# Turning the embedding stage's normalised tile by DMA instead of on TensorE, in a decoder trunk on eight cores

### Which function is being tuned?

```python
def _rmsnorm(x, g):
    xf = x.astype(jnp.float32)
    return xf * lax.rsqrt(jnp.mean(xf * xf, axis=-1, keepdims=True) + EPS) * g.astype(jnp.float32)
...
    xn2 = _rmsnorm(h, norm_ffn)
    h = h + (jax.nn.silu(xn2 @ w_ffn_gate.astype(f32)) * (xn2 @ w_ffn_up.astype(f32))) @ w_ffn_down.astype(f32)

    gate = jax.nn.sigmoid(_rmsnorm(h, norm_ple) @ w_ple_gate.astype(f32))
    h = h + gate * (p_l.astype(f32) @ w_ple_proj.astype(f32))
    return h, s_new, buf_new
...
    y = _rmsnorm(h, norm_final).astype(x.dtype)
```

### Which lines change?

The tile's eight transposes on TensorE and the copy out of PSUM go. VectorE now scales the tile and multiplies it by the norm's weights in one instruction, in the tokens-on-partitions layout (the weights are loaded once, broadcast over the partitions, as `gple`), and writes `xn3`; SyncE then issues a transposing DMA from `xn3` to `xn3T`. ScalarE keeps the square and loses the scaling. The sample path is as it was.

```diff
+    gple = at("gple", 103424, [128, D], F32)
...
+        def turn_x3(i):
+
+            e.wait_ge(*W("xn3", i))
+            if i >= 2:
+                e.wait_ge(*W("pg_ps", i - 2, 1))
+            e.dma_start_transpose(out=xn3T[:, i % 2, :, :], in_=xn3[i % 2][:]).then_inc(*Dm("x_in%d" % (i % 2), "x3", i))
...
+        load_hd(0)
+        load_hd(1)
+        e.dma_start(out=gple[:], in_=nple.partition_broadcast(128)).then_inc(*Dm("gple"))
+        load_hd(2)
+        load_hd(3)
+        turn_x3(0)
+        turn_x3(1)
         for i in range(15):
             e.wait_ge(*W("y", i))
             e.dma_start(out=yp[tok(i), :], in_=yb[:, i % 3, :]).then_inc(*Dm("y_out%d" % (i % 3), i))
             if i + 4 < NT:
                 load_hd(i + 4)
+            if i + 2 < 16:
+                turn_x3(i + 2)
...
-        def turn3(i):
-            pk = tbank(("x3T", i), "xn3T", i)
-            e.wait_ge(*W("xn3", i))
-            for k in range(8):
-                ins = e.transpose(out=pk[:, k * 128:(k + 1) * 128], in_=xn3[i % 2][:, 128 * k:128 * k + 128], identity=ident_b[:])
-            ins.then_inc(*N("x3T_ps", i))
...
-            e.wait_ge(*W("xn3T", i))
+            e.wait_ge(*W("x_in%d" % (i % 2), "x3", i))
...
-            a(x, hd[i % 4][:r, :], AF.Copy, ss[:r, 2, i:i + 1]).then_inc(*N("xn3", i))
...
-        def x3_turned(i):
+        def h2_norm(i):
+
+            e.wait_ge(*W("rs2", i))
+            e.wait_ge(*W("ss2", i))
+            e.wait_ge(*W("h2", i, 1))
...
+            e.scalar_tensor_tensor(out=xn3[i % 2][:], in0=hd[i % 4][:], scalar=ss[:, 2, i:i + 1], in1=gple[:], op0=ALU.mult, op1=ALU.mult).then_inc(*N("xn3", i))
...
         for i in range(15):
+            if i:
+                h2_norm(i - 1)
             h2(i, 0)
...
             h2(i, 1)
-            if i:
-                x3_turned(i - 1)
...
         scaled_S(2, xn3T[:, 0, :, :TS]).then_inc(*N("xn3T", 16))
+        h2_norm(15)
         gated(14, (0,))
         gated(14, (1,))
-        x3_turned(15)
         h3(14)
```

More of the change, by code:

```diff
@@ L136, in build_once @@
     convp = din("convp", [128, 4 * 4 * 8])
-    nfin = din("nfin", [1, D])
+    nfin = din("nfin", [1, D]); nple = din("nple", [1, D])
     yp = dout("yp", [2048, D]); ys = dout("ys", [128, 8 * TS])
@@ L474, in load_hd @@
             e.dma_start(out=hd[i % 4][:, 0:512] if i == 16 else hd[i % 4][:], in_=h1sT if i == 16 else h1s[tok(i), :]).then_inc(*Dm("hd_in%d" % (i % 4), i))
-        for i in range(4):
-            load_hd(i)
+        def turn_x3(i):
[10 more added lines that the diff above has]
+        turn_x3(1)
         for i in range(15):
@@ L1217, in pe @@
             down(i, 1)
-            if i:
-                turn3(i - 1)
         down(15, 0)
@@ L1222, in pe @@
         down_S()
-        turn3(14)
         down(15, 1)
@@ L1228, in pe @@
         gate_half(14, 1)
-        turn3(15)
         gates_S()
@@ L1280, in sq_S @@
                 e.wait_ge(*W("h2", 16, 1))
-                e.wait_ge(*W("x3T_ps", 14))
+                e.wait_ge(*W("x_in0", "x3", 14))
             else:
@@ L1632, in h2_norm @@
             if i >= 2:
-                e.wait_ge(*W("x3T_ps", i - 2))
+                e.wait_ge(*W("x_in%d" % (i % 2), "x3", i - 2))
             a(x, hd[i % 4][:r, :], AF.Square, accum_out=ss[:r, 2, i:i + 1]).then_inc(*N("ss2", i))
-            e.wait_ge(*W("rs2", i))
-            e.wait_ge(*W("ss2", i))
-            a(x, hd[i % 4][:r, :], AF.Copy, ss[:r, 2, i:i + 1]).then_inc(*N("xn3", i))
         def gate(i, halves=(0, 1)):
@@ L2120, in h2 @@
             e.tensor_tensor(out=hd[i % 4][:r, sl], in0=hd[i % 4][:r, sl], in1=B.at(("dn", i, half))[:r, :], op=ALU.add).then_inc(*N("h2", i, half))
-        def x3_turned(i):
[L2123 to L2128, removed]
+        def h2_norm(i):
+            e.wait_ge(*W("rs2", i))
+            e.wait_ge(*W("ss2", i))
+            e.wait_ge(*W("h2", i, 1))
+            if i == 0:
+                e.wait_ge(*W("gple"))
+            e.scalar_tensor_tensor(out=xn3[i % 2][:], in0=hd[i % 4][:], scalar=ss[:, 2, i:i + 1], in1=gple[:], op0=ALU.mult, op1=ALU.mult).then_inc(*N("xn3", i))
         def gated(i, halves=(0, 1)):
@@ L2162, in dve @@
         h_ = hd[0][:, 0:512]
+        h2_norm(14)
         h2(15, 0)
@@ L2168, in dve @@
         e.tensor_tensor(out=h_, in0=h_, in1=B.at(("dn", 16, 0))[:], op=ALU.add).then_inc(*N("h2", 16, 1))
-        x3_turned(14)
         out_y(13)
@@ L2263 @@
     shared = dict(convp=cwp, w_in=f(w_in[0]), w_out=f(w_out[0]), wg=f(w_ffn_gate[0]), wu=f(w_ffn_up[0]), wd=f(w_ffn_down[0]),
-                  wpg=f(w_ple_gate[0]), wpp=f(w_ple_proj[0]), vecs=vecs, convw=cw, nfin=f(norm_final).reshape(1, D))
+                  wpg=f(w_ple_gate[0]), wpp=f(w_ple_proj[0]), vecs=vecs, convw=cw, nfin=f(norm_final).reshape(1, D), nple=f(norm_ple).reshape(1, D))
     in_maps = []
```

### Where does the old version spend its time?

How to read it: one execution, slowest core, us unless ns; L and a number is a source line. 1 busy time by engine, 2 the same in 40 slices (tenths; PEclk the granted TensorE clock), 3 DMA queues, 4 the chain that set the end, 5 groups by cost and what they waited for, 6 DMA issues and landing times.

```text
span 937.3 us, 17021 instructions; the slowest of 8 cores (931.0 to 937.3 us)
## 1 busy us (share of the span) xinstructions
PE 889.8 (95%) x5791; PEld 461.2 (49%) x5791; DVE 435.7 (46%) x670; ACT 384.0 (41%) x679; POOL 164.1 (18%) x289
## 2 busy tenths in 40 slices
PE   3999989999898999999999999999999999999996
PEld 1444445445444544444674654646454444444463
DVE  3365587386645655589312221122113444444445
ACT  2574766594566446554321111211122233333323
POOL 5412203101300221323020000100011122121111
PEclk9999999999999999999999999999999999999998
DMA  9955638405746583952179960230630231331311
GB/s 185 157 150 129 109 75 243 145 9 140 208 54 134 164 235 111 172 161 80 57 104 172 152 91 1 36 55 1 90 101 25 73 96 57 87 97 48 96 60 57
DMA packets 70124, 98.81 MB, mean 105 GB/s; under 512 B 4363, under 2 KB 53131, under 8 KB 70025
## 3 DMA queue, kind: packets, MB, share of 16 engines
q1 hardware_dynamic: 40409, 68.33, 25.3%
q0 software_dynamic: 29632, 29.40, 22.3%
HBM read 100.83 MB, written 27.13 MB: 137 GB/s over the span
## 4 chain that ended last, share of the span: by engine, by line
PE 79%; DVE 7%; issue 5%; ACT 4%; DMA 3%; POOL 1%; SPq 0%; DVEq 0%; ACTq 0%; POOLq 0%
PE pg L872 32%; PE pg L1155 16%; PE pg L728 9%; PE pg L1181 6%; PE pg L845 4%; PE pg L726 2%; PE pg L760 2%; DMA x2s<-x2st 2%; PE pg L1189 1%; DMA hst<-xp 1%; PE pt L710 1%; ACT L L1241 1%; PE pt L1172 1%; PE pg L1164 1%; ACT junk L1240 1%
## 5 line engine op out<-in xcount | busy, mean ns | idle before, releaser
L872 PE MATMUL pg<-xn2T,slot 128*128 128x512 bf16 (+1 forms) x1600 | 289.1, 342 | 0.0
L872 PEld LDWEIGHTS pg<-xn2T,slot 128*128 128x128 bf16 x1600 | 155.3, 98 | 129.3 <-issue 4.1
L1983 DVE TENSOR_TENSOR hid<-hid,pg 128x512 bf16<-128x512 bf16 (+1 forms) x110 | 65.3, 594 | 208.7 <-PE pg L872 201.2
L1155 PE MATMUL pg<-wdn,hid 128*128 128x512 bf16 x704 | 156.7, 379 | 0.0
L1240 ACT ACTIVATE hid<-pg 128x512 bf16<-128x512 f32 (+1 forms) x110 | 57.2, 521 | 219.3 <-PE pg L872 219.2
L1155 PEld LDWEIGHTS pg<-wdn,hid 128*128 128x128 bf16 x704 | 68.3, 98 | 79.3
L516 POOL TENSOR_SCALAR ss<-ss 128x1 f32<-128x1 f32 (+1 forms) x65 | 23.3, 358 | 378.4 <-ACT junk L1240 192.2
L728 PE MATMUL pg<-xnT_odd,win 128*128 128x512 bf16 x256 | 61.1, 394 | 8.2 <-ACT og L1240 6.6
L728 PE MATMUL pg<-xnT_even,win 128*128 128x512 bf16 x256 | 60.7, 394 | 2.6 <-DVE xnT_even L1676 1.5
L1181 PE MATMUL pg<-wpgs,xn3T 128*128 128x512 bf16 x256 | 62.1, 387 | 0.0
L2120 DVE TENSOR_TENSOR hd<-hd,pg 128x512 f32<-128x512 f32 x32 | 22.0, 688 | 82.3 <-PE pg L1155 77.4
(11 more groups left out here) (252 smaller groups left out, 1105.8 us busy)
## 6 DMA issues: line engine op xcount, KB each, us to landing
u<-uds SPq DMA_DIRECT2D x64, 135.0 KB, 3.8
hst<-xp SPq DMA_DIRECT2D x16, 512.0 KB, 5.7
h1s<-hst SPq DMA_DIRECT2D x16, 512.0 KB, 4.6
hd<-h1s SPq DMA_DIRECT2D x16, 512.0 KB, 4.5
yp<-yb SPq DMA_DIRECT2D x15, 512.0 KB, 3.0
xst<-xp SPq DMA_DIRECT2D x11, 512.0 KB, 7.2
win<-w_in POOLq DMA_DIRECT2D x5, 1024.0 KB, 23.5
slot<-wg POOLq DMA_DIRECT2D x5, 1024.0 KB, 12.9
```

The lines of the kernel that those rows point to most:

```text
L872: ins = e.matmul(bk[:, :cn], lhsT=w[:, k, 128 * n:128 * n + 128], rhs=xn2T[min(col, 3)][:, k, c0 - 512 * min(col, 3):c0 - 512 * min(col, 3 ...
L1155: ins = e.matmul(bk[:], lhsT=hid[:, k, tok(i)], rhs=wd[:, k, 512 * half:512 * half + 512], start=(k == 0), stop=(k == 21))
L1983: e.tensor_tensor(out=h_, in0=h_, in1=B.at(("ff", k_, 1))[:, :cn], op=ALU.mult).then_inc(*N("hid", k_))
```

### How fast was the old version?

| | |
|---|---|
| median of three runs | 938.41 us (938.17 to 939.91) |
| the profiled execution, its own time | 938.96 us |
| its span, slowest core (7) | 937.3 us |
| spans of all cores | 931.0 to 937.3 us |
| mean granted TensorE clock, core 7 | 0.990 |
| instructions | 17021 |

### What did the forecast say?

TensorE was taken to bound the kernel, busy 20.00 of 20.00 us in the last stage. Removed transposes -6.75 us plus the last tile's exposed turn +3.0 gave -3.75, a median of 934.7 us, range 932.0 to 940.5.

### What happened to the run time?

Faster: a run takes 0.64% less time than it did.

The changed kernel took 932.4 us (median; 931.7 to 935.4) against 938.8 for the kernel before, run beside it: a ratio of 0.9936, 95% interval 0.9913 to 0.9960, a gain of 6.4 us. Two later comparisons gave 0.9933 (0.9908 to 0.9958) and 0.9932 (0.9912 to 0.9951). The profiled execution took 931.74 us, with a span of 930.1 us on core 5, against 938.96 and 937.3 on core 7: 7.2 us.

The account below looks back on a forecast made before the run.

Parts of the forecast that it names:

- the forecast's own range: Whole kernel: 932.7 to 936.6 us, for a turn landing 3 to 6.9 us after issue; chance 0.49.
- rival A: DMA turn as quick as a plain copy, up to 3 us; whole 6.75 us kept, 931.7 us; chance 0.15.
- 15 x 0.45 = 6.75 us off the chain: Last stage: fifteen of sixteen pieces of eight TensorE transposes lie on the chain, 0.45 us each; removing them gains 6.75 us.
- VectorE's and ScalarE's changes are hidden: Each tile: VectorE 0.06 us more, ScalarE 1.15 us less, both hidden while TensorE works 13.8 us.
- T is hidden in the steady tiles, 13.9 us: Steady tiles: the turn's issue-to-landing time may reach 13.9 us before TensorE waits.
- Rival D: Every tile waits once a turn takes above 13.9 us; some 952 us at 15 us, more with more; chance 0.06.
- gple costs nothing, and tile 0 has 9.6 us: Start of the stage: the 512 KB weights' load is covered (about 3 us otherwise); tile 0's turn has 9.6 us.
- T = 5.0 us: Each tile's DMA turn, issue to landing: 5.0 us, middle of 3.8 and 6.1; range 2.1 to 10.7.
- The last tile is exposed by T - 2.0: Tile 15: the turn is not hidden, costing its issue-to-landing time less 2.0 us; 3.0 us taken.
- One clock fall and the start of a second in the tail: Last gate halves: TensorE's granted clock falls after idling, 1.7 us a fall; included in tile 15's 3.0 us.
- All but sure: Tile 15: a fall of TensorE's clock after 3.7 idle us, under gate half (15,0).
- the sum's formula: Whole kernel's change: the turn's issue-to-landing time less 8.75 us if above about 2.5 us, and -6.75 below.

Follow-up runs that it names:

- the transposes back: Changed kernel with the eight transposes of tiles 0 to 14 on TensorE again, result unused; ratio 1.0005 to the kernel before.
- three turns: Changed kernel with tiles 1 to 14 each turned by DMA three times one after the other; one execution took 932.5 us.
- five turns: Changed kernel with tiles 1 to 14 each turned by DMA five times one after the other; one execution took 987.2 us.
- the doubled turn: Changed kernel with tile 15 turned by DMA twice, the second time after the first has landed; ratio 1.0011 to the kernel before.
- half turns: Changed kernel with each tile's turn issued as two DMAs of half its columns; one execution took 934.0 us.
- `h2_norm(15)` ahead of the wait: Changed kernel with tile 15's multiply ahead of VectorE's wait for tile 14's last gate half and the sample tokens' scaling; ratio 0.9911 to the kernel before.
- `h2_norm(15)` behind it: Changed kernel with tile 15's multiply ahead of the sample tokens' scaling but behind VectorE's wait for tile 14's last gate half; ratio 0.9925 to the kernel before.
- the filler: 18 unused transposes of a constant ahead of the last sample sum: kernel before 0.9987; with tile 15's multiply behind VectorE's wait 0.9950, ahead of it 0.9921.

### Why was the prediction right, and where it was not?

The range (932.0 to 940.5) held the time and the sign was right. The point, 934.7, was 2.3 us too high, and the time lies just under the forecast's own range (932.7 to 936.6), where rival A stood. By its steps:

- *15 x 0.45 = 6.75 us off the chain.* Right: 6.7 us between `down`'s begin and the first sample sum, and 6.5 us lost again with the transposes back.
- *VectorE's and ScalarE's changes are hidden.* Right. The multiply took 1284 ns by the same grouping as the earlier trace rows (forecast from line 2150: 1276).
- *T is hidden in the steady tiles, 13.9 us.* Right as far as tried: no wait at T = 3.3 and none with three turns. Rival D priced the latency alone as the limit; with five turns SyncE's queue set the tile's length.
- *gple costs nothing, and tile 0 has 9.6 us.* Right: no wait there, with no turn landing later than 5.0 us after its issue. The load itself took 7.8 us to land behind two hd loads, not the 3 us that a store had, but that was covered too.
- *T = 5.0 us.* **This step failed**: the term was mis-sized. T is 3.3 us (median), and 3.0 in the last tile, where nothing stood ahead of the turn on SyncE's queue. I scaled u<-uds, 3.8 us for 135 KB, by its bytes; as it came out, the better neighbour was the plain store of the same bytes, 2.1 us in the earlier trace rows, plus what SyncE takes longer to issue (1.23 us against 0.33 for that store in the timeline). The Trainium skill's 1309 ns for a 128x128 block by DMA (VectorE: DVE Perf Modes, The three transpose paths), taken eight times, does not hold for this tile: eight blocks in 3.0 to 3.3 us are some 0.4 each. The Trainium skill's sentence that transposing DMAs are as fast as plain ones (Advanced Engine Details and Errata, X-Bar Transpose (TRN2)) comes nearer; beside 2.0 for ys in this trace the turn is 1.0 to 1.3 us slower, and its issue is 0.9 us longer.
- *The last tile is exposed by T - 2.0.* The place was right, with a 1.87 us wait behind line 1720's successor, and the doubled turn showed it exposed whole. The size, T - 2.0, had 2.1 us of clock in it (one fall of 1.7 and 0.4 for the start of a second), and that was wrong.
- *One clock fall and the start of a second in the tail.* **This failed too.** The clock fell on one core of eight, and not on the slowest. The kernel before had paid 1.6 us for such a fall; the changed kernel mostly did not. That is a gain which no term of the sum had. "All but sure" after 3.7 idle us was never put to the test by the change, as TensorE idled 1.87 us; with the doubled turn, 5.56 us, the clock fell on all eight cores.

With T = 3.0 the sum's formula gives -5.75, and with its 2.1 us of clock taken out as well, about -7.8; the spans show -7.2 and the medians -6.4. Both errors went the same way, and the time stayed in the range because its lower end reached to rival A. A's 931.7 us was the nearest number, and its T (up to 3) was nearly met, but not its mechanism: the turn was not wholly hidden, 0.9 us was lost to it, and the clock gave 1.6 back.

What stays open is when exactly the clock falls here. Profiled cores with the lower clock in one of the last two gate halves: before 6 of 8 (TensorE idle 1.1 us, then the sum's one-column matmuls for 1.1), changed kernel 2 of 24 (wait 1.9, three executions), half turns 3 of 8 (wait 2.5 to 2.7), doubled turn 8 of 8 (wait 5.6 to 6.0), `h2_norm(15)` ahead of the wait 0 of 8 (idle 0.75 ahead of the sum), `h2_norm(15)` behind it 0 of 8 and with the filler 2 of 8 (in both, wait 1.9 ahead of the sample gates). The runs with the transposes back, three turns and five turns end as the changed kernel does, and there it is 0 of 24. Each is one execution, save the changed kernel's three. The same wait thus came with and without a fall. The filler shows that filling the idle time in the kernel before keeps the clock up; why 0.75 us of it did no harm was not tried.

### What carries over to other kernels?

Where TensorE is the bound and its instructions stand end to end, a transpose moved to a DMA was worth just TensorE's time for it here, as long as the latency (here 3.3 us for a 128x1024 bf16 tile) and the issuing queue both fitted into the tile. Look at the last tile by itself: there the latency is bare, and where the producer stands in its engine's order, wait instructions included, was worth another microsecond in the profile. For a DMA that has no row, the plain DMA of the same bytes and the longer issue would have been the better price here, though the issue was measured only afterwards. Count clock falls that the kernel already pays as something that a change in the tail may take away.

### What did the runs show of the hardware?

- A transposing DMA held SyncE for 1.23 us, a plain one of twice the bytes for 0.34 to 0.39; half the size held it about as long (1.18 to 1.22).
- Turns one after the other landed every 3.0 to 3.1 us, and took 4.9 to 6.8 us where they were issued right behind a 512 KB store and a 512 KB load on the same queue.
- A turn of 256 KB made some 1,057 packets under 512 B, and over twelve steady tiles (720.0 to 891.2 us before, 725.3 to 891.1 after) the DMA engines' mean busy share went from 0.26 to 0.41, without making the y stores slower (3.0 us in both).
